# Gated mixer trunk on eight cores: the bias of v moved from a two-row product to VectorE, weight blocks waited for one by one, evictions reordered

## What was changed

It does four things. (1) The 66 two-row products go, with `bias_setup` and its load; a 128x1024 fp32 broadcast of the bias (512 KB) is loaded once per pass, VectorE adds it on the way from PSUM to SBUF (`v_bias`), ScalarE applies the GELU in place in SBUF, and VectorE takes the statistics one half chunk behind (`v_ahead`). (2) A weight block is waited for at its first product: V1 apart from V0, the halves of PA in `fold`, and in `ple` the three blocks GATE0, PROJ, GATE1, which were all waited for ahead of the first product. (3) ScalarE's order changes: `z` and `ga`/`gb` of tile B, `vn` in pass 0, `relu` against `squares`, `gate` against `x_copy`. (4) VectorE's order changes with it: `pool(B, p, 7)` after the fold copies, `relu_sq` of tile A earlier.

```diff
             def v_stage(s, p):
-                    q.wait_ge(*dBv(0, 2))
...
-                    for half, b in enumerate((b0, b1)):
+                    for half in range(2):
+                        b = block(p, V0 + half)
...
-                        bk = banks(1, aV[s](p, i))[0]
+                        bk = banks(1, dVb[s](p, i))[0]
...
-                            e.matmul(PS[:, bk, :], h, WB[:, b, k * 512:(k + 1) * 512], start=(k == 0), stop=False)
-                        v0 = g.l * 1024 + half * 512
-                        e.matmul(PS[:, bk, :], ONEB[0:2, :], VB2[0:2, v0:v0 + 512], start=False, stop=True).then_inc(
-                            mV[s].hit(p, i), 1)
+                            m = e.matmul(PS[:, bk, :], h, WB[:, b, k * 512:(k + 1) * 512], start=(k == 0), stop=(k == 7))
+                        m.then_inc(mV[s].hit(p, i), 1)
...
-            def ple(s, p, b, between):
+            def ple(s, p, between):
                 def proj(oc):
+                    b = block(p, PROJ)
...
-                side("G", mG, s, p, 0, b[0], xb, ready, ends, g.cbs, between)
+                side("G", mG, s, p, 0, block(p, GATE0), xb, ready, ends, g.cbs, between)
                 for oc in range(4):
                     proj(oc)
-                rows("G", mG, s, p, 4, b[2], xb, ready, ends, g.cbs, after=proj)
+                rows("G", mG, s, p, 4, block(p, GATE1), xb, ready, ends, g.cbs, after=proj)
...
-                bs = [block(p, GATE0), block(p, PROJ), block(p, GATE1)]
-                ple(A, p, bs, lambda: sums(B, p, FFO))
-                ple(B, p, bs, lambda: sums(A, p, PLE))
+                ple(A, p, lambda: sums(B, p, FFO))
+                ple(B, p, lambda: sums(A, p, PLE))
...
             def v(s, p, *every):
-                    q.wait_ge(*mV[s](p, i))
-                    e.activation(out=S[s].vt(c)[:, half * 512:(half + 1) * 512], in_=PS[:, tile["V", s, p, i][0], :],
-                                 func=AF.Gelu_apprx_tanh).then_inc(aV[s].hit(p, i), 1)
+                    q.wait_ge(*dVb[s](p, i))
+                    e.activation(out=vt, in_=vt, func=AF.Gelu_apprx_tanh).then_inc(aV[s].hit(p, i), 1)
...
+            def v_bias(s, p, *every):
+                    q.wait_ge(*mV[s](p, i))
+                    e.tensor_tensor(out=S[s].vt(c)[:, sl], in0=PS[:, tile["V", s, p, i][0], :], in1=VB[:, sl],
+                                    op=ALU.add).then_inc(dVb[s].hit(p, i), 1)
...
+            def v_ahead(s, p, i0, n):
+                for i in range(i0, n):
+                    v_bias(s, p, i)
+                    v_stats(s, p, i - 1)
+                v_stats(s, p, n - 1)
...
                 if p == 0:
-                    bias_setup()
                     h_norm(B, 0, *range(8))
...
                     pool(B, p, 0, 1, 2)
-                    v_stats(A, p, 0)
+                    v_bias(A, p, 0)
                     pool(B, p, 3)
-                    v_stats(A, p, *range(1, 8))
-                v_stats(B, p, *range(8))
+                    v_ahead(A, p, 1, 8)
+                v_bias(B, p, 0)
+                v_ahead(B, p, 1, 8)
...
+                e.dma_start(out=VB[:], in_=bvbc_d[:, l * 1024:(l + 1) * 1024]).then_inc(s_bv.hit(p, 0), 16)
...
                 gb(A, p, 1, 2, 3)
-                z(B, p, 4)
+                z(B, p, 4, 5, 6)
                 ga(B, p, 4, 5)
-                z(B, p, 5)
+                z(B, p, 7)
                 ga(B, p, 6, 7)
-                gb(B, p, 0)
-                z(B, p, 6, 7)
-                gb(B, p, 1, 2, 3)
+                gb(B, p, 0, 1, 2, 3)
```

More of the change, by code:

```diff
@@ L206, in build_nc @@
     cpack_d = nc.dram_tensor("cpack", [128, NCONST], F32, kind="ExternalInput").ap()
-    bvrow_d = nc.dram_tensor("bvrow", [2, L * 1024], F32, kind="ExternalInput").ap()
+    bvbc_d = nc.dram_tensor("bvbc", [128, L * 1024], F32, kind="ExternalInput").ap()
     wsT_d = nc.dram_tensor("wsT", [128, L * 1024], F32, kind="ExternalInput").ap()
@@ L228, in build_nc @@
         WSB = sb("WSB", [128, 1024], BF16)
-        VB2 = sb("VB2", [2, L * 1024], BF16)
+        VB = sb("VB", [128, 1024], F32)
         CPACK = sb("CPACK", [128, NCONST], F32)
@@ L259, in build_nc @@
         w_in = [Steps(sem("w%d" % i)) for i in range(NWBUF)]
-        s_cst, s_xh, s_bv = sem("cst"), sem("xh"), sem("bv")
+        s_cst, s_xh = sem("cst"), sem("xh")
         s_x0 = [[sem("x0%s%d" % (n, d)) for d in range(4)] for n in "AB"]
@@ L264, in build_nc @@
         s_p = [Sig(sem("pA"), 1, 16), Sig(sem("pB"), 1, 16)]
-        s_ws, s_bs = Sig(sem("ws"), 1, 16), Sig(sem("bs"), 1, 16)
+        s_ws, s_bs, s_bv = (Sig(sem(n), 1, 16) for n in ("ws", "bs", "bv"))
         s_fold = [[sem("fold%d%d" % (l, h)) for h in range(2)] for l in range(L)]
@@ L287, in build_nc @@
         dM, dR, dE, dEp = pair("dM", 12), pair("dR", 16), pair("dE", 8), pair("dEp", 3)
-        dInit, dBv = sig("dInit", [3, 0, 0, 0]), sig("dBv", [3, 0, 0, 0])
+        dInit, dVb = sig("dInit", [3, 0, 0, 0]), pair("dVb", 8, v_halo)
         dWs, dMask, dFold = sig("dWs", 3), sig("dMask", 8), sig("dFold", [16, 16, 0, 0])
@@ L427, in halo_heads, with v_stage @@
                 m.then_inc(mHalo.hit(0, 1), 1)
-            def v_stage(s, p, b0, b1):
+            def v_stage(s, p):
                 g = SPAN[p][s]
                 if p == 0:
-                    q.wait_ge(*dBv(0, 2))
                     q.wait_ge(*dHh(0, 7))
                 for c in g.chunks:
-                    for half, b in enumerate((b0, b1)):
+                    for half in range(2):
+                        b = block(p, V0 + half)
                         i = 2 * (c - g.c0) + half
-                        bk = banks(1, aV[s](p, i))[0]
+                        bk = banks(1, dVb[s](p, i))[0]
                         tile["V", s, p, i] = [bk]
@@ L455, in sgu_head, with fold @@
                 m.then_inc(mSG[s].hit(p, h), 1)
-            def fold(p, bp, bs):
+            def fold(p):
+                bp = block(p, POOLW)
                 q.wait_ge(*dFold(p, 7))
                 for half in range(2):
+                    bw = block(p, PA0 + half)
                     for g in range(4):
@@ L469, in fold @@
                                 m = e.matmul(PS[:, bk, :], WB[:, bp, at:at + 128],
-                                             WB[:, bs[half], (g * 2 + dc) * 512:(g * 2 + dc + 1) * 512],
+                                             WB[:, bw, (g * 2 + dc) * 512:(g * 2 + dc + 1) * 512],
                                              start=(dc == 0), stop=(dc == 1))
                             m.then_inc(mFold.hit(p, i), 1)
-            def ple(s, p, b, between):
+            def ple(s, p, between):
                 g = SPAN[p][s]
                 def proj(oc):
+                    b = block(p, PROJ)
                     q.wait_ge(*s_p[s](p, 0))
@@ L481, in proj @@
                         for bk, (c0, w) in zip(bks, g.cbs):
-                            m = e.matmul(PS[:, bk, 0:w], WB[:, b[1], kc * 1024 + oc * 128: kc * 1024 + (oc + 1) * 128],
+                            m = e.matmul(PS[:, bk, 0:w], WB[:, b, kc * 1024 + oc * 128: kc * 1024 + (oc + 1) * 128],
                                          PB[s][:, kc, c0 - g.r[0]:c0 - g.r[0] + w], start=(kc == 0), stop=(kc == 1))
@@ L541, in tensor_program @@
                 for s in (A, B):
-                    v_stage(s, p, block(p, V0), block(p, V1))
+                    v_stage(s, p)
                     in_rows("GA", mGA, aGA, s, GA0, 0)
@@ L551, in tensor_program @@
                 if p < L:
-                    fold(p, block(p, POOLW), [block(p, PA0), block(p, PA1)])
+                    fold(p)
                 in_rows("GB", mGB, aGB, B, GB1, 4, after=lambda i: sgu_head(B, p, i))
@@ L716, in u @@
                 for i in every:
-                    if p == 0 and s == B:
-                        q.wait_ge(*dBv(0, 2))
                     in_chunk("U", mU, aU, AF.Gelu_apprx_tanh, 3, 8, s, p, i)
@@ L746, in v @@
                     c, half = i // 2 + g.c0, i % 2
-                    if c >= 2:
-                        q.wait_ge(*dT[s](p, 3))
-                    q.wait_ge(*mV[s](p, i))
-                    e.activation(out=S[s].vt(c)[:, half * 512:(half + 1) * 512], in_=PS[:, tile["V", s, p, i][0], :],
-                                 func=AF.Gelu_apprx_tanh).then_inc(aV[s].hit(p, i), 1)
+                    vt = S[s].vt(c)[:, half * 512:(half + 1) * 512]
+                    q.wait_ge(*dVb[s](p, i))
+                    e.activation(out=vt, in_=vt, func=AF.Gelu_apprx_tanh).then_inc(aV[s].hit(p, i), 1)
             def v_norm(p):
@@ L757, in v_norm, with vn @@
                 e.activation(out=RSTD[:], in_=RSTD[:], func=AF.Exp, scale=-0.5).then_inc(aVr.hit(p, 1), 1)
-            def vn(s, p, c):
+            def vn(s, p, *every):
                 q.wait_ge(*dNmr(p, 0))
-                e.activation(out=S[s].vn(c), in_=S[s].vt(c), func=AF.Identity, scale=RSTD[:, s, c + 1:c + 2],
```

(66 more changed lines are left out.)

## What the kernel has to compute

```python
h = rmsnorm(x, pre_mix_g[i])
proj = h @ w_in[i] + b_in[i]                       # (B, S, 5120)
z = proj[..., :1024]
uv = gelu(proj[..., 1024:3072]); u, v = uv[..., :1024], uv[..., 1024:]
gates = sigmoid(proj[..., 3072:]).reshape(B, S, 2, D)
ya = pool_mixer(z, pool_w[i], pool_scale[i]) @ w_pa[i]
yb = sgu_mixer(u, v, ...) @ w_pb[i]                # LayerNorm of v, 128x128 position mixing, times u
x = x + rmsnorm((gates[:, :, 0] * ya + gates[:, :, 1] * yb) @ w_o[i], post_mix_g[i])
h = rmsnorm(x, pre_ffn_g[i])
x = x + rmsnorm(square(relu(h @ w_ff1[i])) @ w_ff2[i], post_ffn_g[i])
gate = sigmoid(x @ w_ple_gate[i]); e = p[i] @ w_ple_proj[i]
x = x + rmsnorm(gate * e, post_ple_g[i])           # the "PLE" stage
```

## The kernel as it stood

| | before |
|---|---|
| time, median of 3 runs (lowest to highest) | 2158.5 us (2156.14 to 2161.95) |
| profiled execution: its own time, span | 2157.85 us, 2156.0 us |
| spans of the eight cores | 2142.4 to 2156.0 us |
| busy: PE, VectorE, ScalarE | 2062.1, 1092.2, 836.0 us (96, 51, 39% of the span) |
| chain that ended last | PE 86%, DMA 4%, VectorE 4%, issue 3%, ScalarE 2% |
| granted TensorE clock, mean | 0.99 |
| two-row bias products (L444) | 66 |
| GELU eviction of one half chunk of v (L750), 128x512 | 0.60 us |
| statistics of one half chunk (L1108); aggregate of two (L1112) | 0.69 us; 0.21 us |
| VectorE op on 128x512 out of PSUM (L1184) | 0.69 us |
| one `pool` call of window 4, tile B (639.93 to 642.59 us) | 2.7 us |

### One profiled run, no edit

One profiled execution on the slowest core, in us unless ns is written; L12 is line 12 of the kernel. 1 busy time (PEld: TensorE's weight loads), 2 busy tenths in 40 slices (PEclk: granted clock), 3 DMA queues, 4 the chain that ended last, 5 costly groups with the idle time before them and its releaser, 6 DMA issues.

```text
span 2156.0 us, 30636 instructions; the slowest of 8 cores (2142.4 to 2156.0 us)
## 1 busy us (share of the span) xinstructions
PE 2062.1 (96%) x10810; PEld 1034.0 (48%) x10810; DVE 1092.2 (51%) x1738; ACT 836.0 (39%) x1338; POOL 81.8 (4%) x154
## 2 busy tenths in 40 slices
PE   5999989999899899999999999999999999999996
PEld 2565756665544444444444444444434344444442
DVE  3548475313773857531384465741167375753137
ACT  3463054212655306421274522631166450642125
POOL 0000000000000000000000000000000000000000
PEclk9999999999999999999999999999999999999998
DMA  8334434534343353454576334444343344335332
GB/s 189 61 60 99 88 59 70 98 59 83 66 79 59 88 98 59 72 96 75 109 171 164 59 79 75 87 83 78 59 79 70 59 97 78 60 69 98 69 58 79
DMA packets 36663, 180.00 MB, mean 83 GB/s; under 512 B 3362, under 2 KB 6562, under 8 KB 18594
## 3 DMA queue, kind: packets, MB, share of 16 engines
q0 software_dynamic: 22624, 147.87, 38.1%
q1 hardware_dynamic: 13348, 29.09, 4.1%
q10 hardware_dynamic: 544, 1.08, 0.2%
HBM read 309.11 MB, written 12.58 MB: 149 GB/s over the span
## 4 chain that ended last, share of the span: by engine, by line
PE 86%; DMA 4%; DVE 4%; issue 3%; ACT 2%; DVEq 0%; ACTq 0%; SPq 0%; POOLq 0%
PE PS L358 66%; PE PS L375 10%; PE PS L442 6%; DMA WB<-wst 2%; PE PS L395 1%; PE PS L444 1%; PE PS L482 1%; DMA XB<-xT 1%; DMA U2B<-bvrow 1%; DMA XA<-xT 1%; DVE S L1086 1%; PE PS L453 0%; DVE XA L1256 0%; ACT U1A L669 0%; PE PS L401 0%
## 5 line engine op out<-in xcount | busy, mean ns | idle before, releaser
L358 PE MATMUL PS<-U0A,WB 128*128 128x512 bf16 (+2 forms) x2304 | 402.2, 333 | 0.8 <-ACT U4B L712 0.6
L358 PE MATMUL PS<-U0B,WB 128*128 128x512 bf16 x1792 | 395.6, 379 | 5.1 <-ACT U56B L740 5.1
L358 PEld LDWEIGHTS PS<-U0A,WB 128*128 128x128 bf16 x2304 | 223.5, 98 | 164.6 <-issue 2.9
L358 PEld LDWEIGHTS PS<-U0B,WB 128*128 128x128 bf16 x1792 | 173.6, 98 | 209.1 <-issue 6.6
L786 ACT ACTIVATE TMP<-PS 128x512 f32<-128x512 f32 (+1 forms) x256 | 151.0, 599 | 247.9 <-PE PS L358 222.7
L669 ACT ACTIVATE U1A<-PS 128x512 f32<-128x512 f32 (+1 forms) x64 | 37.2, 600 | 423.4 <-PE PS L375 216.8
L1506 POOL DMA_DIRECT2D WB<-wst x138 | 73.9, 536 | 1934.3 <-PE PS L358 1284.8
L358 PE MATMUL PS<-U3A,WB 128*128 128x512 bf16 (+1 forms) x640 | 118.2, 338 | 0.0
L358 PE MATMUL PS<-U3B,WB 128*128 128x512 bf16 x512 | 117.7, 379 | 0.0
L1223 DVE TENSOR_TENSOR U1A<-U1A 128x512 bf16<-128x512 f32 (+3 forms) x64 | 44.1, 690 | 98.4 <-ACT U1A L669 98.4
L358 PE MATMUL PS<-U2A,WB 128*128 128x512 bf16 (+1 forms) x480 | 93.3, 343 | 0.0
(11 more groups left out here) (206 smaller groups left out, 2770.3 us busy)
## 6 DMA issues: line engine op xcount, KB each, us to landing
WB<-wst POOLq DMA_DIRECT2D x132, 1024.0 KB, 9.3
wfold<-WB SPq DMA_DIRECT2D x4, 1024.0 KB, 4.2
outT<-XA SPq DMA_DIRECT2D x16, 256.0 KB, 3.5
outT<-XB SPq DMA_DIRECT2D x16, 256.0 KB, 6.1
WB<-wfold POOLq DMA_DIRECT2D x4, 1024.0 KB, 6.3
WB<-wst POOLq DMA_DIRECT2D x6, 512.0 KB, 6.0
XB<-xT SPq DMA_DIRECT2D x4, 512.0 KB, 13.0
U2A<-wsT SPq DMA_DIRECT2D x4, 512.0 KB, 6.0
```

Of the source, the lines that this page charges most:

```text
L358: m = e.matmul(PS[:, bk, 0:w], WB[:, b, k * kstride + fi * 128: k * kstride + (fi + 1) * 128], rhs(k, c0, c0 + w), start=(k == 0), stop=(k ...
```

## Expected

TensorE, busy 96% of the span and 86% of the chain, was taken as the bound; gains of 28 + 15.6 + 6 + 7 = 57 us, perhaps 3 more, less 4, gave 2103 us, between 2092 and 2123 us.

## Timing with the edit

Faster: a run takes 3.8% less time than it did.

The changed kernel takes 0.9622 of the time of the kernel before, 95% interval 0.9598 to 0.9646: of 2158.96 us (median, measured together) 81.6 us go, which leaves 2077 us. Its profiled execution took 2076.34 us. (Half of its timed executions fell into a disturbed state of the chip, so the plain median of all, 2155.02 us, tells nothing; the ratio, like those of the experiments, is of undisturbed ones.) The forecast was 2103 us, 2092 to 2123 us.

The account below looks back on a forecast made before the run.

Parts of the forecast that it names:

- The two-row bias product: v stages: each of the 66 two-row bias products costs 0.42 us on the chain; removing them gains 28 us.
- The start: Kernel start: without the bias setup holding VectorE, tile B's first product waits about 5 us less, plus 2 us of slow products.
- VectorE falling behind its pool calls: v evictions behind six 2.7 us pool calls per pass: if none stayed hidden, 65 us return, 2166 us; no own chance given.
- the charge of 4 us for the longer path to the LayerNorm: After v's last half chunk: one more 0.69 us VectorE op per pass, and VectorE's close pace; 4 us taken off.
- the bare sum of 57 us: Whole kernel: 28 + 15.6 + 6 + 7 us of gains, before the evictions' 3 us and the 4 us taken off.
- The PLE weight waits and the slow products behind them: PLE stage, four passes: nearly all of 15.6 us waiting for weight blocks goes, plus 6 us of slow products after waits.
- The reordered evictions: ScalarE's and VectorE's new eviction orders: may give 3 us more, on top of the summed gains.
- 8 us for this (6 and 2): Slow products after TensorE's idling: 2 us behind each of three PLE waits, 6 us, and 2 us at the start.

## Review

### Why the prediction was wrong

The change made the kernel 81.6 us faster (0.9622, 0.9598 to 0.9646), and 56 us, to 2103 us, were forecast, at most 67 us. The gains that it named are real, and three of the four were about right in size; the fourth, the new order of the evictions, was put at 3 us and gave 24 to 27 us, which is nearly all that is missing.

1. **The two-row bias product, 28 us forecast: right.** The forecast read it as 0.42 us a product. The v stages of the four passes became 6.8, 6.7, 7.3 and 6.7 us shorter, 27.5 us. With the product kept but made over 128 rows, 126 of them zero, 13 us went. So about half of its price was its 512 columns, and the other half was the change of rows: neither the two-row weight load nor the 128-row load behind it was made under the product before, which took 0.2 us more for each of the 66.
2. **The start, 7 us forecast: right.** Without the bias setup VectorE normalises tile B earlier, and 6.3 us went on the median core, 8.4 us on the one that was slowest before. The move of the bias alone, with the old waits and orders, gave 32 to 33 us (about 2123 us).
3. **VectorE falling behind its pool calls, 2166 us: did not happen.** This was the strongest case against the change: VectorE would empty the banks of v late. Its add of the bias and its statistics take 1.4 us of the 1.72 us of a half chunk, and TensorE waits for neither. Nor was the charge of 4 us for the longer path to the LayerNorm due: 0.9 us showed in the first pass and 0.3 us in the third. (The 2166 us are the bare sum of 57 us with 65 us added; from the 2103 us of the forecast it would be 2168 us.)
4. **The PLE weight waits and the slow products behind them, 21.6 us forecast: about right.** With the block-by-block waits alone the kernel took 0.9913 of its time, 19 us less, and its PLE stages won 18.5 us on the median core; on top of the moved bias the same edit gave 22 us. The whole change won 24 us in these stages (29 us on the core that was slowest before), but the rest of that is the new order: in the first pass TensorE stood idle for 3.9 us until ScalarE's gates were out, with slow products behind, and that stayed until gates, squares and copies changed places.
5. **The reordered evictions, 3 us forecast: this is the step that failed.** The new orders alone took 24 us off (0.9889, 0.9872 to 0.9906), and 27 us on top of the other two parts; with the old orders put back the changed kernel takes 2101.86 us, almost the forecast. The forecast worked out the bias product, the weight waits and the start from rows, and gave the orders a round number without one, though the waits of TensorE in the kernel before had it: 7.8 us for ScalarE's gates, 5.1 us for its pooling inputs, 3.6 us for VectorE's `relu` squares, 4.6 us for VectorE at the folds; 21 us, each behind an eviction that the change moves. With the orders alone some 17 us of these go, and the slow products behind the longer ones with them (the change as a whole leaves some 5 us of such waits).
6. **The idle time is not the whole price of a wait.** In the first MLP the order turned 3.60 us of idling into 1.44 us, and the 32 products behind it went from 6.58 to 3.76 us: 5 us for a wait that became 2.2 us shorter. With 60 dummy products in the PLE waits of the old kernel, and no weight earlier, it took 0.9970 of its time (0.9959 to 0.9982). The Trainium skill says it in "TensorE: Matmul & The Clock Gate", section "HAM oscillation — how this bites in real kernels": a wait for a DMA between bursts of products drops the array's clock and the next burst starts slow. The trace agrees: 0.42 us instead of 0.216 us a product behind 3.5 us of waiting for a weight block (eight products in 3.37 us, third pass, core 5), 34 us at the lower level on core 5 before, none after between 26 and 2060 us. The forecast had 8 us for this (6 and 2). TensorE was idle for some 5 us of the 34 us, so half speed cost about 14 us in all (an estimate from these rows); the part behind the evictions is what the forecast left out.
7. **The slowest core.** In the two profiled executions, of the 82 us 73 us went on the median core; the other 8 or 9 us are that the slowest core was 11 us behind the median before and is 2 us behind after. Core 5 won more than the median at the start and in every PLE stage: before, it waited 22.7 us for weight blocks and ran 34 us at the lower clock, core 0 only 20.4 us and 27 us, which makes 2.3 and 3.4 us of the 6.3 us between their spans. This is no property of core 5: in 14 further executions of the kernel before, another core was slowest most of the time, and the slowest stood 3 to 10 us behind the median, against 4 us in the second one of the changed kernel. Why the blocks landed later on one core than on another was not tried.

The main cause of the measured outcome, then, is that 82 us of two-row products, idling and slow products behind the idling left TensorE's queue, in three parts: 32 to 33 us by the bias on VectorE, 24 to 27 us by the order of the evictions, and 19 to 22 us by waiting for each weight block at its first product. Alone they add up to 75 to 76 us, and the missing 6 us are within what the intervals leave open (some 4 us either way for the orders and for the waits). The second of these is the one that the forecast missed.

### What to carry to other kernels

Before the size of a reordering is guessed, sum the rows of the bounding engine's waits whose releaser the new order moves, and add the slow products behind the longer ones. Here that was 21 us of idling and some 5 us of slow products (an estimate: behind two of these waits core 5 spent 10 us at half speed), and 24 to 27 us were measured; not all of the idling went, and what the slowest core gained beyond the median made up for it, so the close agreement is in part luck. A wait that is taken away is worth its full length only if the next resource is ready; look at which releaser stands behind it. An engine off the critical path with half its time free can take over work out of PSUM: here it cost 1.3 us in all. That issuing the statistics one half chunk behind the add is needed for this was not tried.

### What the runs showed of the hardware

- A product with two rows costs 0.42 us in a stream of 128-row products where one of 128 rows costs 0.216 us (66 products: 28 us and 14 us). The load itself is no slower, 90 ns against 98 ns, in line with the Trainium skill ("TensorE: Matmul & The Clock Gate", section "LDWEIGHTS (loading the stationary operand)", by which the rows don't matter for its length). It is only not made under the product before it, and the 128-row load behind it isn't either (each starts with its own product, where the loads of 128-row streams start 0.21 us ahead). Filling the rows up with zeros took 13 us off.
- TensorE's clock fell to 1.2 GHz behind idling of 3.5 to 6.1 us in seven places of the old kernel (core 5), behind 2.53 us of idling in a fold of the kernel with the new waits alone (core 5), and, on one core, behind 60 small products and 2.29 us of idling; in the changed kernel it did not fall behind 1.4, 1.7 and 1.8 us.
- Full clock from the first long run of products to the last gate products can be had: in the changed kernel all eight cores hold 1.00 from 28.5 us to 2055 us of 2074 us.
